# HGRN2 inside a hybrid decoder trunk: decay levels masked apart and summed by accumulating matmuls

## What was changed

Every unit now has its own scores for all 8 levels: a tile holds four levels of one unit and one head, where it held one level of four units. VectorE multiplies each tile by the four masks and writes all levels, apart from one another, to a larger `h_pm` (8 x 128 columns for a head); the zeroing of `h_pm` is gone. The sum over levels is made by TensorE: `hgrn_out` runs 16 matmuls for a unit, 8 for each head, which accumulate in one PSUM bank. TensorE alternates between the scores of unit `u + 1` and the outputs of unit `u`. On ScalarE two operations of DeltaNet's end move from ahead of the output copies to between them.

```diff
--- before.py
+++ after.py
@@ -276,7 +276,7 @@
         assert o_w + NL * HALF <= o_g1
         hz = lambda it, lv: view(Z_AT[it] + lv * HALF, HALF)
         hz_d = nc.dram_tensor("hz_d", (T // HALF * CT, P, NL * HALF), f32, kind="Internal").ap()
-        h_pm = [view(o, 2, 4 * P).rearrange("p a (n t) -> p a n t", n=4) for o in (o_g2 + 2 * T, o_ht + 6 * T)]
+        h_pm = [view(o, 2, NL + 1, P) for o in (o_g2 + 2 * T, o_ht + 6 * T)]
         H_DS = (4, 2)
         hdec = sb("hdec", [CT, NT])
         NIT = CT * NHALF
@@ -546,13 +546,17 @@
 
         def act_tail(act, link, stats):
 
-            act.wait_ge(s["g_os"], NT)
-            nc.scalar.activation(fin_sq, d_o, ACT.Square).then_inc(s["f_act"], 1)
-            act.wait_ge(s["f_ss"], 1)
-            nc.scalar.activation(fin_ss[:, :], fin_ss[:, :], ACT.Sqrt, bias=epsc[:, 0:1],
-                                 scale=1.0 / HD).then_inc(s["f_act"], 1)
             for u in range(NU):
-                act_hgrn_o(act, u)
+                if u >= 1:
+                    act_hgrn_o(act, u - 1)
+                if u == 1:
+                    act.wait_ge(s["g_os"], NT)
+                    nc.scalar.activation(fin_sq, d_o, ACT.Square).then_inc(s["f_act"], 1)
+                elif u == 4:
+                    act.wait_ge(s["f_ss"], 1)
+                    nc.scalar.activation(fin_ss[:, :], fin_ss[:, :], ACT.Sqrt, bias=epsc[:, 0:1],
+                                         scale=1.0 / HD).then_inc(s["f_act"], 1)
+            act_hgrn_o(act, NU - 1)
             act.wait_ge(s["h_os"], NU)
             nc.scalar.activation(n_sq[1], h_o, ACT.Square).then_inc(s["n_sq"], 1)
             tr = [0]
@@ -643,19 +647,17 @@
                 v.tensor_scalar(yT[:, slot(6 + c), hf * HALF:(hf + 1) * HALF], psum[4 + i][:, :],
                                 pcol[:, PC["gain"] + 6 + c:PC["gain"] + 7 + c], None, ALU.mult).then_inc(s["f_out"], 1)
 
-            for i in range(2):
-                link(v.memset(h_pm[i], 0.0))
-            for t in range(2 * NIT * (NL + 1)):
-                it, lv, par = t // (2 * NL + 2), t // 2 % (NL + 1), t % 2
-                dve.wait_ge(s["h_scr"], t + 1)
-                if lv >= 1:
-                    dve.wait_ge(s["h_pm"], t - 1)
-                if lv == 0 and par == 0 and it >= 2:
-                    dve.wait_ge(s["h_o"], 4 * (it - 1))
-                v.copy_predicated(h_pm[it % 2][:, par], bc(levT[:, lv].bitcast(i32), 1, [P, 4, P]),
-                                  psum[t % 6][:, :].rearrange("p (n t) -> p n t", n=4)).then_inc(s["h_pm"], 1)
-                if t % 4 == 3:
-                    gdn_finish(t // 4)
+            for u in range(NU):
+                for b in range(2):
+                    for par in range(2):
+                        t = 4 * u + 2 * b + par
+                        dve.wait_ge(s["h_scr"], t + 1)
+                        if t % 4 == 0 and u >= 2:
+                            dve.wait_ge(s["h_o"], u - 1)
+                        v.tensor_tensor(h_pm[u % 2][:, par, 4 * b:4 * b + 4],
+                                        psum[t % 6][:, :].rearrange("p (l t) -> p l t", l=4),
+                                        levT[:, 4 * b:4 * b + 4], ALU.mult).then_inc(s["h_pm"], 1)
+                gdn_finish(u)
 
             def fox_out(g):
                 i, c = fox_step(g)
@@ -716,35 +718,37 @@
         def pe_tail(pe, mm, transposes):
             rows = lambda h: slice(HD * (h % 2), HD * (h % 2) + HD)
             hd = lambda h: slice(h * HD, (h + 1) * HD)
-            def hgrn_scores(it, lv):
+            def hgrn_scores(u):
+                it, n4 = u // 4, u % 4
                 c = it // NHALF
-                t = (it * (NL + 1) + lv) * 2
-                if lv == 0:
+                part = slice(n4 * P, (n4 + 1) * P)
+                tok = slice((it % NHALF) * HALF + n4 * P, (it % NHALF) * HALF + (n4 + 1) * P)
+                if n4 == 0:
                     pe.wait_ge(s["h_l0"] if it % 2 == 0 else s["h_l1"], 16 * (it // 2 + 1))
-                if t >= 6:
-                    pe.wait_ge(s["h_pm"], t - 4)
-                for n4 in range(4):
-                    part = slice(n4 * P, (n4 + 1) * P)
-                    tok = slice((it % NHALF) * HALF + n4 * P, (it % NHALF) * HALF + (n4 + 1) * P)
-                    for par in range(2):
-                        to = psum[(t + par) % 6][:, part]
-                        if lv < NL:
-                            ins = mm(to, hz(it, lv)[rows(par), part], hz(it, lv)[rows(par), part],
-                                     start=True, stop=True)
-                        else:
-                            ins = mm(to, a_f[rows(par), c, tok], a_q[rows(par), c, tok], start=True, stop=True)
-                        if n4 == 3:
-                            ins.then_inc(s["h_scr"], 1)
+                for b in range(2):
+                    t = 4 * u + 2 * b
+                    if t >= 6:
+                        pe.wait_ge(s["h_pm"], t - 4)
+                    for lv in range(4 * b, 4 * b + 4):
+                        for par in range(2):
+                            to = psum[(t + par) % 6][:, (lv % 4) * P:(lv % 4 + 1) * P]
+                            if lv < NL:
+                                ins = mm(to, hz(it, lv)[rows(par), part], hz(it, lv)[rows(par), part],
+                                         start=True, stop=True)
+                            else:
+                                ins = mm(to, a_f[rows(par), c, tok], a_q[rows(par), c, tok], start=True, stop=True)
+                            if lv % 4 == 3:
+                                ins.then_inc(s["h_scr"], 1)
 
             def hgrn_out(u):
-                c, n, it, n4 = u // NT, u % NT, u // 4, u % 4
-                if n4 == 0:
-                    pe.wait_ge(s["h_pm"], (it + 1) * 2 * (NL + 1))
+                c, n = u // NT, u % NT
+                pe.wait_ge(s["h_pm"], 4 * u + 4)
                 if u >= 2:
                     pe.wait_ge(s["h_os"], u - 1)
-                for par in range(2):
-                    ins = mm(psum[6 + u % 2][rows(par), 0:P], a_i[:, n, hd(2 * c + par)], h_pm[it % 2][:, par, n4],
-                             start=True, stop=(n == 0))
+                for lv in range(NL + 1):
+                    for par in range(2):
+                        ins = mm(psum[6 + u % 2][rows(par), 0:P], a_i[:, n, hd(2 * c + par)], h_pm[u % 2][:, par, lv],
+                                 start=(lv == 0), stop=(n == 0 and lv == NL))
                 for par in range(2 if n else 0):
                     ins = mm(psum[6 + u % 2][rows(par), 0:P], hS[rows(par), c, n], h_qe[rows(par), c, n * P:(n + 1) * P],
                              start=False, stop=True)
@@ -753,12 +757,11 @@
             pe.wait_ge(s["g_os"], NT)
             pe.wait_ge(s["h_Sv"], CT)
             pe.wait_ge(s["x_row"], 1)
-            for it in range(NIT + 1):
-                for lv in range(NL + 1):
-                    if it < NIT:
-                        hgrn_scores(it, lv)
-                    if it >= 1 and lv >= 4:
-                        hgrn_out(4 * (it - 1) + lv - 4)
+            hgrn_scores(0)
+            for u in range(NU):
+                if u + 1 < NU:
+                    hgrn_scores(u + 1)
+                hgrn_out(u)
 
             def gdn_transposes(i):
                 c, hf = i // 2, i % 2
```

## The program it belongs to

```python
diff = bi[:, :, :, None, :] - bi[:, :, None, :, :]
decay = jnp.where(causal, jnp.exp(jnp.where(causal, diff, 0.0)), 0.0)
scores = jnp.einsum('bhtk,bhsk,bhtsk->bhts', qi, ki, decay)
o = jnp.einsum('bhts,bhsv->bhtv', scores, vi) + jnp.einsum('bhtk,bhkv->bhtv', qi * jnp.exp(bi), state)
```

## Where the time went without the edit

| | |
|---|---|
| time, median of 3 runs | 1313.19 us (1309.09 to 1313.21) |
| the profiled execution | 1309.09 us, span 1307.3 us |
| PE busy | 1199.9 us (92%) |
| DVE busy | 482.5 us (37%) |
| ACT busy | 387.5 us (30%) |
| chain that ended last | PE 83%, DVE 6%, issue 4%, ACT 3%, DMA 3% |

### Profiler output for the unedited kernel

One profiled execution on the slowest core, in us unless ns is written; L12 is line 12 of the kernel. 1 busy time (PEld: TensorE's weight loads), 2 busy tenths in 40 slices (PEclk: granted clock), 3 DMA queues, 4 the chain that ended last, 5 costly groups with the idle time before them and its releaser, 6 DMA issues.

```text
span 1307.3 us, 16786 instructions
## 1 busy us (share of the span) xinstructions
PE 1199.9 (92%) x6820; PEld 653.7 (50%) x6820; DVE 482.5 (37%) x1124; ACT 387.5 (30%) x745; POOL 111.9 (9%) x118
## 2 busy tenths in 40 slices
PE   5799999999999999897898888788879999999986
PEld 4444754446544899764554444455643333333332
DVE  5322324111599265974512221234531212211216
ACT  3203551112675232136651000366201111111113
POOL 1000012220000000011000000111011111111100
PEclk9899999999999999898999999889769999999999
DMA  5311112221113442603040003401149999999719
GB/s 182 113 33 33 33 54 76 76 73 61 33 64 148 149 122 52 234 2 129 2 161 1 0 1 134 193 33 49 49 177 418 419 419 416 421 416 419 293 60 360
DMA packets 67448, 199.52 MB, mean 153 GB/s; under 512 B 25780, under 2 KB 42404, under 8 KB 56612
## 3 DMA queue, kind: packets, MB, share of 16 engines
q1 hardware_dynamic: 59328, 181.39, 36.2%
q0 software_dynamic: 7456, 16.92, 3.3%
q10 hardware_dynamic: 580, 0.05, 0.0%
HBM read 172.63 MB, written 35.14 MB: 159 GB/s over the span
## 4 chain that ended last, share of the span: by engine, by line
PE 83%; DVE 6%; issue 4%; ACT 3%; DMA 3%; ACTq 0%; POOL 0%; DVEq 0%; POOLq 0%
PE bank L2334 29%; PE bank L1434 13%; PE bank L1495 7%; PE bank L1460 7%; PE bank L1550 2%; PE bank L1510 2%; PE bank L1420 2%; PE bank L2442 2%; PE bank L780 1%; DMA arena<-y_d 1%; PE bank L808 1%; PE bank L2323 1%; PE bank L732 1%; PE bank L838 1%; PE bank L1569 1%
## 5 line engine op out<-in xcount | busy, mean ns | idle before, releaser
L2334 PE MATMUL bank<-arena 128*128 128x512 f32 (+3 forms) x1088 | 379.3, 509 | 1.6 <-DVE arena L2139 1.6
L2334 PEld LDWEIGHTS bank<-arena 128*128 128x128 f32 x1088 | 206.9, 191 | 168.8 <-issue 154.1
L1434 PE MATMUL bank<-arena 128*32 128x512 f32 x1536 | 170.9, 597 | 2.0 <-DVE arena L1197 2.0
L1434 PEld LDWEIGHTS bank<-arena 128*32 128x32 f32 x1536 | 50.9, 111 | 116.8 <-issue 116.8
L1915 ACT ACTIVATE arena<-bank 128x512 f32<-128x512 f32 (+1 forms) x64 | 32.9, 514 | 225.5 <-PE bank L2334 225.2
L1495 PE MATMUL bank<-arena 128*128 128x512 f32 x220 | 95.6, 593 | 0.0
L1460 PE MATMUL bank<-arena 128*32 128x512 f32 x768 | 87.4, 595 | 0.7 <-ACT arena L1106 0.7
L1206 DVE TENSOR_TENSOR arena<-arena,bank 128x256 f32<-128x256 f32 x25 | 10.5, 422 | 168.7 <-ACT arena L1102 148.9
L1903 ACT ACTIVATE arena<-arena 128x1024 f32<-128x1024 f32 x26 | 27.4, 1056 | 139.5 <-DVE arena L1266 106.2
L1495 PEld LDWEIGHTS bank<-arena 128*128 128x128 f32 x220 | 41.4, 190 | 49.7 <-issue 49.7
L1266 DVE TENSOR_TENSOR arena<-arena,bank 128x512 f32<-128x512 f32 x32 | 22.1, 689 | 115.2 <-PE bank L1495 87.8
(11 more groups left out here) (371 smaller groups left out, 1575.2 us busy)
## 6 DMA issues: line engine op xcount, KB each, us to landing
arena<-in_w_e_gu SPq DMA_DIRECT2D x27, 2048.0 KB, 14.9
arena<-in_w_e_dn SPq DMA_DIRECT2D x33, 1024.0 KB, 14.2
arena<-in_w_in SPq DMA_DIRECT2D x11, 1024.0 KB, 5.1
arena<-y_d SPq DMA_DIRECT2D x8, 1024.0 KB, 6.2
arena<-hz_d SPq DMA_DIRECT2D x4, 1792.0 KB, 7.8
arena<-in_w_e_gu SPq DMA_DIRECT2D x6, 1024.0 KB, 9.7
arena<-in_w_e_gu SPq DMA_DIRECT2D x12, 512.0 KB, 12.9
pk_d<-arena SPq DMA_DIRECT2D x8, 640.0 KB, 2.9
```

Of the source, the lines that this page charges most:

```text
L1434: ins = mm(bank[part, :], hgT[:, k, part], w_gu(es[i] % NB, k), start=(k == 0), stop=(k == KT - 1))
L2334: ins = mm(psum[PROJ_BANKS[u % 3]][0:rows, 0:n], lhs(k), rhs(k), start=(k == 0), stop=(k == KT - 1))
```

## On the chip

Run time went up by 1.1%.

The kernel took 1327.62 us (median of 4 runs, 1326.8 to 1328.86) against 1313.2 us before: a ratio of 1.0114, 95% interval 1.0092 to 1.0137, or 12 to 18 us slower. The profiled execution of the changed kernel has a span of 1327.7 us; it started the score stage 2.1 us later than the one of before, in code that is the same in both, so the stage is compared by its own length, not by the two spans. A stage length is that of one profiled execution.

A forecast was written before the change was run, and what follows sets the result against it. TensorE was taken to bound the score stage: 70.2 us of work against 52.6 us, 17.6 more, plus 3 us for turns and clock, about 21 us on the path, giving 1334 us, range 1325 to 1342.

The forecast's parts named there:

- Direction, range and mechanism: Whole kernel: slower (chance 0.93), 1325 to 1342 us, because the sum over levels moves from VectorE's writes to TensorE's PSUM accumulation.
- The price of one matmul: Output matmuls in the score stage: 0.062 us a record, so 512 records take 31.5 us.
- That TensorE would set the pace and wait little: Score stage: a unit costs TensorE 4.4 us and VectorE 2.8 us, so TensorE waits little for VectorE.
- The sum of TensorE's work: Score stage: scores 34.9, outputs 31.5 and state records 3.8 us make 70.2 us, 17.6 more than the old stage.
- the state's part: TensorE's 56 state records in the score stage: about 0.068 us each, adding 3.8 us.
- The allowance: Score stage: 3 us added for many turns between the two matmul shapes and a clock of 0.94 rather than 1.
- The strongest way to the other side: Score stage: added outputs hidden under score matmuls, VectorE's 47.6 us bounding it, kernel at 1308 us; faster given 0.04.

## Looking back

### Why the prediction was right, and which term it mis-sized

The main cause of the measured outcome is 224 more output matmuls on TensorE, in the score stage (from HGRN2's first score to the first FoX score), which TensorE then paces alone. The change replaced VectorE's in-place merge of eight decay levels by eight accumulating matmuls for each head of a unit, 256 instead of 32. With everything else of the change kept and only one level summed, the kernel took 1309.89 us, level with before (ratio 0.9985, 0.9957 to 1.0014); with nothing of the change but the matmuls (the old kernel, each of its 32 run eight times) it took 1332.45 us (ratio 1.0132, 1.0083 to 1.0181). The change itself took 1327.62 us, ratio 1.0114 (1.0092 to 1.0137).

- **Direction, range and mechanism held.** 1334 us, 1325 to 1342, was forecast, and 1327.62 us measured, in the lower part of the range: a rise of 14.4 us by the medians where 20.8 was forecast.
- **The price of one matmul held.** The prediction took it from matmuls of the same shape in the FoX stage, 1.97 us for a row of 32 records (a row is matmuls of one kind in succession; a float32 matmul has two records, and the two heads take turns). The added ones took 1.90 to 1.92 us for 32.
- **That TensorE would set the pace and wait little held.** It was busy for 68.88 of 68.88 us of the stage; VectorE waited 20.5 us for it. So VectorE's work could not matter, nor whether a multiplication by a mask (683 ns) takes as long as the copy did (710 ns).
- **The sum of TensorE's work held within 2%, in part by luck.** Forecast 70.2 us, measured 68.9: scores 33.2 (not 34.9), outputs 16 x 1.91 = 30.5 (31.5), the state's part 14 x 0.37, about 5.1 (3.8). Two terms were too high and one too low. The scores were priced by a row of 16 that pays for one turn from another shape of matmul, where a row now has 32. The state's part was priced at 0.068 us a record, which is that row's price (1.09 / 16), but its rows have only 4 records and took 0.37 us, 0.09 a record. Against a stage of 52.3 us that is 16.6 us more, where 17.6 was forecast.
- **The allowance was the term that failed.** 3 us were put on top for turns between two shapes of matmul and for a clock below full speed, and the sum needed none of it. The turns had been counted already: 1.09 us for 16 score records and 1.97 us for 32 of the other shape were read from rows that each followed matmuls of another shape, the second after a wait of 0.74 us as well. The granted clock was 0.53, near its 1.2 GHz level, over the first unit of scores (3.63 us, where the first 32 records took 3.61 before the change), which the 33.2 us hold, and 1.00 from there on, where TensorE did not pause.
- **The strongest way to the other side did not come.** The outputs would have had to run in the shadow of the scores; the chain shows them one after the other, 1.98 us of scores and 1.90 us of outputs in each unit.

Why 24.6 us of added matmuls (16 x (1.91 - 0.37)) cost 16.6: some 8 us went into time that TensorE had lost in the old stage. It did not save turns: it went back from outputs to scores 11 times in the old order and goes 14 times in the new one. Busy time of each engine over the old stage, in the columns us, PE, PEld, DVE, ACT, POOL, granted clock, DMA share, GB/s:

```profile
522.67:574.99 52.32, 47.78 (x634) 39.48 (x634) 47.62 (x72) 7.66 (x18) 2.01 (x3) 0.93 0.39 147
```

TensorE was idle for 4.5 us of it (52.32 - 47.78), and is for none of the new stage. In a stretch of low clock, granted 0.50 at its lowest, 64 score records took 5.51 us, where 64 took 3.77 us at a clock of 1.00 in the old kernel with its outputs repeated: 1.7 us more. The rest, some 2 us, is not traced piece by piece; score rows that started after a wait, or ran longer behind VectorE, account for some of it (80 records from 560.07 us took 5.38 us, and by 0.056 us a record and 0.20 a row they would be some 4.7, an estimate).

The runs that summed fewer levels show the same in steps. The new order with one level had a stage 2.6 us shorter than the old; the next 10.4 us of TensorE work, up to four levels, lengthened it by 5.4; the last 14.2 us, up to eight, by 13.7. The time rose by 12 to 18 us, which holds the stage's 16.6; a difference of two us between stage and median is not resolved.

### What to carry to other kernels

Moving a reduction from VectorE's in-place writes into PSUM accumulation is not free where TensorE is near its limit too: add up each engine's own work for one unit of the loop, and where one sum is clearly larger, it is close to the new time (68.9 us, TensorE busy for all of it). Near a tie the stage is longer than either sum: with one level summed both engines were busy for 46.0 us, and the stage took 49.8. Here added matmuls cost about half their price from one level to four (5.4 of 10.4 us), and nearly all of it beyond (13.7 of 14.2). Price a new matmul by a row of the same shape and about the same length in the same trace, as a short row costs more for each record; where that row already begins with a change of shape, do not add the change again. Read the gain of the reordering apart from the cost of the work that came with it: with one level summed the kernel kept the new order and was level with before (ratio 0.9985, 0.9957 to 1.0014).

### What the runs showed of the hardware

**Starting a row has a price of its own.** Score matmuls use 64 rows of the array and 128 columns, outputs 128 rows and 64 columns. A row of 4 output records took 0.37 us and one of 32 took 1.90 to 1.92: about 0.055 us a record, and 0.15 us that a row pays once. Scores took 1.09 us for 16 and 1.98 for 32: 0.056 us a record and 0.20 a row. Where scores followed on scores the step came once: 64 records behind one turn took 3.77 us in the old kernel with repeated outputs, and four rows of 16 would be 4.4. Within a row the two heads alternate between two tiles at no such step. The Trainium skill, "TensorEngine Tiling (Array Packing)", section "Tiling Modes", says that a change of the tiling mode drains TensorE, while a change of tile alone does not; these rows agree and put 0.15 to 0.20 us on it. The price is not peculiar to a change of mode: with one level summed, scores that went on after a wait for VectorE, behind scores of the same shape, took 0.94 us for 12 records, of which 12 x 0.056 is 0.67:

```profile
537.24 0.94 PE L736 MATMUL bank<-arena 64*128 64x128 f32 x12 [0.86 <-DVE arena L657]
```

**Two half-width matmuls share the array.** The two heads of an output lie in different column halves. Later in the kernel before, matmuls over the full array show in the chain (start us, us, what) as

```profile
698.33 13.75 PE bank L1495 x32
```

that is 0.430 us a record of 512 columns, or 0.107 for 128, taken as a quarter. A half-width record of 128 columns took 0.055 to 0.060, about half of that. The Trainium skill, "TensorE: Matmul & The Clock Gate", section "Part 3: Packing small matmuls — row/col tiling", has small matmuls at different tile positions run concurrently in the same array, and the trace agrees.

**Accumulating cost the same as overwriting.** A row of 32 output records took 1.90 to 1.92 us where the levels were accumulated in one bank, and 1.90 us in the old kernel with its outputs repeated, where each matmul began anew in the bank.

**The clock fell after a pause that VectorE made.** In the kernel before, VectorE's 2.25 us reduction for DeltaNet held TensorE up by 2.1 us. Busy time and granted clock of the kernel before around it:

```profile
532.60:534.60 2.00, 1.16 (x16) 1.00 (x16) 2.00 (x2) 0.00 (x0) 0.00 (x0) 1.00 0.50 181
534.60:536.00 1.40, 0.05 (x2) 0.05 (x2) 1.40 (x4) 0.32 (x1) 0.00 (x0) 1.00 0.93 369
536.00:538.00 2.00, 2.00 (x24) 2.00 (x26) 2.00 (x4) 0.00 (x0) 0.00 (x0) 0.65 0.22 90
538.00:540.00 2.00, 2.00 (x22) 2.00 (x22) 2.00 (x4) 0.00 (x0) 0.00 (x0) 0.50 0.06 25
540.00:541.40 1.40, 1.40 (x28) 1.28 (x26) 1.40 (x4) 0.00 (x0) 0.00 (x0) 1.00 0.00 0
```

TensorE ran 0.05 us in the 1.4 us up to 536.0, and the clock went to 0.50, its 1.2 GHz level, between 538 and 540 us. VectorE was busy throughout (15.12 of 15.12 us from 526.28 to 541.40), so how much of the slow stretch reached the stage's length is not shown. In the old kernel with its outputs repeated TensorE ran 0.00 of the 1.38 us up to 535.40, and its clock fell to 0.50 as well. In the changed kernel the same reduction stopped nothing, and the clock stood at 1.00 from 528.44 us to the end of the stage.
